# Turning the modulation rows: four plain transposes and a sum on VectorE, or products with a selecting table

## The edit

The four products with `sel_c` become four transposes with the identity, whose results fill the bank (4 x 128 columns instead of 8). VectorE reduces the four strips' columns of each turned tile to one pair of columns and then adds the bias in place.

```diff
             def turn_mod(self, l, b, bk):          # VectorE
                 self.e.wait_ge(ada_turned, n.at("ada_turned", (l, b)))
-                nc.vector.tensor_tensor(mod[:, 4 * b:4 * b + 4, :], bank[bk][:, 0:8].rearrange("p (j s) -> p j s", s=2),
-                                        bias_cols[:, l, 4 * b:4 * b + 4].unsqueeze(2).broadcast_to([P, 4, 2]), ALU.add).then_inc(mod_ready, 1)
+                cols_ = mod[:, 4 * b:4 * b + 4, :]
+                self.order(nc.vector.tensor_reduce(cols_, bank[bk][:].rearrange("p (j g c) -> p j c g", j=4, g=4)[:, :, 0:2, :], AX.X, ALU.add))
+                nc.vector.tensor_tensor(cols_, cols_, bias_cols[:, l, 4 * b:4 * b + 4].unsqueeze(2).broadcast_to([P, 4, 2]),
+                                        ALU.add).then_inc(mod_ready, 1)
                 n.put("mod_ready", ("turn", l, b))

             def turn_mod(self, l, b, bk):          # TensorE
                 self.e.wait_ge(ada_rows, n.at("ada_rows", (l, b)))
                 for i in range(4):
-                    ins = nc.tensor.matmul(bank[bk][:, 2 * i:2 * i + 2], mod_rows[:, bk % 2, i * P:(i + 1) * P], sel_c,
-                                           start=True, stop=True, skip_group_check=True)
+                    ins = nc.tensor.transpose(bank[bk][:, i * P:(i + 1) * P], mod_rows[:, bk % 2, i * P:(i + 1) * P], ident)
                 ins.then_inc(ada_turned, 1)
```

## What the kernel has to compute

```python
def modulate(h, shift, scale):
    return h * (1 + scale) + shift

def adaln(cond, w, b):
    return jnp.split(jax.nn.silu(cond) @ w + b, 6, axis=-1)

def layer(x, ctx, c, c_ctx, w_ada, b_ada, ...):
    sh1, sc1, gt1, sh2, sc2, gt2 = [m[:, None, :] for m in adaln(c, w_ada, b_ada)]
    csh1, csc1, cgt1, csh2, csc2, cgt2 = adaln(c_ctx, w_ada, b_ada)
    px = modulate(rms_norm(x, g1), sh1, sc1) @ w_in
    ...
    x = x + gt1 * mix_x
    x = x + gt2 * squared_relu_mlp(modulate(rms_norm(x, g2), sh2, sc2), w1, w2)
```

## Baseline

| | |
|---|---|
| time before, median of 3 runs | 1641.45 us (1640.12 to 1643.22) |
| profiled execution, own time | 1642.18 us |
| its span | 1640.4 us |
| PE busy | 1587.1 us (97%) |
| PEld busy | 1295.9 us (79%) |
| DVE busy | 1025.9 us (63%) |
| ACT busy | 794.2 us (48%) |
| mean granted TensorE clock | 0.989 |

### One profiled run, no edit

The page is one execution under the profiler, slowest core; times in us unless marked ns, Lnnn a source line. Parts: engine busy times, 40 slices in busy tenths (PEclk is TensorE's granted clock), DMA queues, the critical chain, the costliest instruction groups (busy, mean ns, idle before and its releaser), DMA issues.

```text
span 1640.4 us, 23516 instructions
## 1 busy us (share of the span) xinstructions
PE 1587.1 (97%) x9190; PEld 1295.9 (79%) x9190; DVE 1025.9 (63%) x1569; ACT 794.2 (48%) x1346; POOL 115.2 (7%) x130
## 2 busy tenths in 40 slices
PE   6999999999999998998999999999999999999999
PEld 3864777788888887567898878769998787799987
DVE  3636645663366327566675566868885558778863
ACT  3536624551245224565664456644454456545442
POOL 0111000000000001100000031010000011000000
PEclk8999999999999999999999999999999999999999
DMA  9438533883367433575998689436665596346653
GB/s 347 151 108 281 214 91 123 276 272 107 103 229 278 149 90 92 175 262 182 327 316 284 211 273 309 142 104 178 182 183 190 180 330 210 103 142 182 189 183 115
DMA packets 201005, 322.41 MB, mean 197 GB/s; under 512 B 14576, under 2 KB 100864, under 8 KB 200768
## 3 DMA queue, kind: packets, MB, share of 16 engines
q1 hardware_dynamic: 192992, 293.51, 55.7%
q0 software_dynamic: 7680, 27.34, 4.6%
q10 hardware_dynamic: 224, 0.07, 0.0%
HBM read 298.27 MB, written 22.61 MB: 196 GB/s over the span
## 4 chain that ended last, share of the span: by engine, by line
PE 90%; DVE 4%; DMA 2%; ACT 2%; issue 1%; POOL 1%; SPq 0%; POOLq 0%; DVEq 0%; ACTq 0%
PE bank L2047 54%; PE pair_bank L2047 21%; PE bank L2116 2%; PE bank L2339 1%; PE bank L2319 1%; PE pair_bank L2308 1%; PE pair_bank L2359 1%; PE bank L2249 1%; PE bank L2133 1%; PE bank L2581 1%; DMA raw<-in_w_ada 1%; PE bank L2143 1%; DMA raw<-in_w_mlp 1%; PE bank L2229 1%; DVE w_lo L1467 1%
## 5 line engine op out<-in xcount | busy, mean ns | idle before, releaser
L1467 DVE TENSOR_TENSOR w_lo<-raw,w_hi 128x1024 fp32r<-128x1024 f32 (+1 forms) x374 | 447.7, 1219 | 287.3 <-ACT w_hi L1101 285.5
L1101 ACT CAST w_hi<-raw 128x1024 fp32r<-128x1024 f32 (+2 forms) x416 | 428.0, 1044 | 390.9 <-PE bank L2047 284.4
L2047 PE MATMUL pair_bank<-act_hi,w_hi 128*128 128x256 f32 (+1 forms) x736 | 231.1, 314 | 9.0 <-DVE w_lo L1467 3.4
L2047 PE MATMUL pair_bank<-act_hi,w_lo 128*128 128x256 f32 (+1 forms) x736 | 227.6, 309 | 0.0
L2047 PE MATMUL pair_bank<-act_lo,w_hi 128*128 128x256 f32 (+1 forms) x736 | 227.5, 309 | 0.0
L2047 PE MATMUL bank<-w_hi,hid_lo 128*128 128x512 f32 x560 | 221.3, 395 | 0.0
L2047 PE MATMUL bank<-w_hi,hid_hi 128*128 128x512 f32 x560 | 221.3, 395 | 0.0
L2047 PE MATMUL bank<-w_lo,hid_hi 128*128 128x512 f32 x560 | 221.3, 395 | 0.0
L2047 PE MATMUL bank<-w_hi,act_hi 128*128 128x512 f32 (+2 forms) x528 | 207.4, 393 | 4.9 <-DVE act_lo L1576 2.1
L2047 PE MATMUL bank<-w_hi,act_lo 128*128 128x512 f32 (+2 forms) x528 | 200.6, 380 | 0.0
L2047 PE MATMUL bank<-w_lo,act_hi 128*128 128x512 f32 (+2 forms) x528 | 200.5, 380 | 0.0
(11 more groups left out here) (237 smaller groups left out, 2121.9 us busy)
## 6 DMA issues: line engine op xcount, KB each, us to landing
raw<-in_w_mlp SPq DMA_DIRECT2D x128, 512.0 KB, 4.5
raw<-in_w_in SPq DMA_DIRECT2D x112, 512.0 KB, 4.3
raw<-in_w_ada SPq DMA_DIRECT2D x96, 512.0 KB, 5.9
raw<-in_w_gate SPq DMA_DIRECT2D x44, 512.0 KB, 3.7
raw<-in_w_up SPq DMA_DIRECT2D x44, 512.0 KB, 3.8
raw<-in_w_down SPq DMA_DIRECT2D x44, 512.0 KB, 3.5
split_lo<-w_lo POOLq DMA_DIRECT2D x36, 512.0 KB, 5.1
w_lo<-split_lo SPq DMA_DIRECT2D x36, 512.0 KB, 4.9
```

The costliest lines, as they stand in the source:

```text
L1101: nc.scalar.copy(hi_of(i)[:, 0:w], raw[:, i % RAW, 0:w]).then_inc(hi_ready, 1)
L1467: nc.vector.tensor_tensor(w_lo[:, i % RAW, 0:w], raw[:, i % RAW, 0:w], hi_of(i)[:, 0:w].bitcast(F32), ALU.subtract).then_inc(lo_ready, 1)
L2047: ins = nc.tensor.matmul(o, a[x], b[y], start=first and i == 0, stop=True, skip_group_check=True)
```

## Timing with the edit

New time over old: 0.9963, so close to no change.

The changed kernel takes 1635.53 us, median of 6 runs (1630.14 to 1636.43), beside 1641.51 us (1639.97 to 1643.32) for the kernel before. The ratio is 0.9963, 95% interval 0.9951 to 0.9974, which is 6.1 us less (4.3 to 8.0 us).

A forecast was written before the change was run, and what follows sets the result against it. The prediction took TensorE, busy in 97% of the span, to bound the kernel. It summed 1641.45 + 0 (TensorE) + 0.5 (VectorE's sum) = 1641.9 us, 8 in 10 between 1638.9 and 1644.9.

The forecast's parts named there:

- The clock: Whole kernel, rival in the experiments: gain comes from a different start and less time at lower clock, anywhere between 1630 and 1641 us.
- the span belongs to TensorE: Whole kernel: TensorE is busy in 97% of the span and holds 90% of the chain of waits.
- the count of records in a group of turns: TensorE's modulation groups: four records take 42.11 to 42.58 us, so eight for a group of plain turns take 0.9 us.
- 0 in all, within 1.6 us: TensorE's 16 modulation groups: each changes by 0.0 us, perhaps 0.1 either way.
- the 0.5 us for VectorE: TensorE's waits on the modulation, once at 24 us and perhaps once at 42 us: about 0.5 us.
- paced by their weights: TensorE's turns and products: weights of 128x128 set the pace, not 2 or 128 columns moved; eight records take about 0.9 us.
- The sum on VectorE: VectorE, one added reduction per group: 0.19 us plus 0.04 us wait, 3.7 us in 16 groups, most of it hidden.
- The prediction's way to a slower time: Sums delay the bank's next product and weight subtractions; all 3.7 us plus 1.6 us of slower turns arrive: 1646.8 us.
- The range of 3 us to either side: Whole kernel's time: 8 in 10 between 1638.9 and 1644.9 us, around 1641.9 us.
- a time faster by over 0.2%: Whole kernel's time: outcome faster than before by more than 0.2%, chance 0.09.

## Looking back

### Why the prediction was wrong

**The main cause of the outcome.** The change takes 64 records off TensorE, which is busy in 97% of the span: a 32-bit product with the table was two records, a plain turn is one. From the start of each group to the next row of TensorE that gives 5.6 us, and 6.1 us (4.3 to 8.0) were measured. Each side was tried alone. The turns without VectorE's sum took 5.7 us less than the kernel before, the sum alone 0.3 us more (not to be told from nothing), the turns issued twice, 128 records again, the time of before (ratio 1.0003), and products made one record each by another number type 4.3 us less. The clock is not the cause: at one and the same mean clock, 0.990, executions of the changed kernel took 1634.7 to 1636.4 us and those of the kernel before 1640.6 to 1642.9 us.

**That the span belongs to TensorE was right.** It holds 90% of the chain before and 89% after, and most of what was taken off it arrived: 6.0 us less busy time on the changed line, 6.1 us (4.3 to 8.0) less in all. It did not arrive everywhere: at 28 us TensorE waits for VectorE's weight subtraction, and start to start nothing changed there (2.21 us before, 2.20 after).

**The step that failed was the count of records in a group of turns.** The prediction said: "four records at 42.11 take until 42.58, eight therefore 0.9 us", as if a turn were two records like a product. The same mistake stands ahead of the prediction, where a turn is said to show as two records. But that row, with its four records in 0.47 us, was already a whole group of four turns: the source (`turn_x`) issues exactly four at that place. And the filler turns (`keep_busy`), which the source issues 28 at a time, stand in the trace of the kernel before as 28 records:

```profile
240.15 3.22 PE L2128 MATMUL bank<-const 128*128 128x128 f32 x28
```

So the count could be read from the trace before. In the changed kernel a group measured 0.50 us, not 0.9, against 0.91 us before. The term "0 in all, within 1.6 us" should have been about 0.4 us less for each of 16 groups, 6.4 us, and with the 0.5 us for VectorE the sum would have been near 1635.5 us. That this comes so close to the 1635.53 us measured is in part luck, as the rows give 5.6 us for the sixteen groups and not 6.4.

**That small turns and products are "paced by their weights", not by their columns, was right about the columns.** One record takes the same time to the next with 2 and with 128 columns: with the turns issued twice eight of them took 0.93 us, eight records of products 0.91. But the duration of the weight load did not set it either: loads of 141 ns (turns) and 191 ns (products) made no difference to that. What does set it is not shown. The Trainium skill, page "TensorE: Matmul & The Clock Gate", section "Part 4: PE-mode transpose", gives about 275 ns for a 128x128 turn in one kernel's context, beside a figure in isolation that it took in bf16. The trace agrees, with a mean of 279 ns for a record of a 32-bit turn, and as these records overlap, the price of one in a row is the 0.12 us from start to start.

**The sum on VectorE was sized well.** The reduction was estimated at 0.19 us and took 184 ns, and the next operation followed it 0.04 us after its end, as estimated. Most of it is hidden, as forecast. It shows at the start. VectorE's timeline of the changed kernel has reduction and bias in a row, then what TensorE waits for:

```profile
22.53 0.19 DVE L1498 TENSOR_REDUCE mod<-bank 128x8 f32<-128x32 f32 x1 [0.36 <-PE bank L2135]
22.76 0.17 DVE L1499 TENSOR_TENSOR mod<-mod,bias_cols 128x8 f32<-128x8 f32 x1
23.13 0.17 DVE L1537 TENSOR_SCALAR mscale<-mod 128x4 f32<-128x4 f32 x1 [0.20 <-DVE mod L1499]
```

TensorE's wait for the activations behind it was 0.59 us before, 0.87 us in the changed kernel, and 0.64 us with the turns but without the sum, in this order:

```profile
25.82 0.63 PE L2162 MATMUL pair_bank<-const,xn 128*128 128x128 f32 x4 [0.59 <-DVE wide L1555]
```

```profile
24.68 0.63 PE L2163 MATMUL pair_bank<-const,xn 128*128 128x128 f32 x4 [0.87 <-DVE wide L1557]
```

```profile
24.88 0.63 PE L2162 MATMUL pair_bank<-const,xn 128*128 128x128 f32 x4 [0.64 <-DVE wide L1556]
```

So the sum costs 0.23 us there. At 42 us a wait of 0.31 us for a weight subtraction appeared in the changed kernel, and with the turns but without the sum it was 0.24 us:

```profile
42.44 0.50 PE L2048 MATMUL bank<-w_hi,act_hi 128*128 128x512 f32 x1 [0.24 <-DVE w_lo L1467]
```

Most of that wait is therefore not the sum's (0.07 us): TensorE comes there sooner, and the subtraction does not. Together the sum costs 0.30 us at these two places. With the products kept and the sum added, the waits there were 0.81 us in place of 0.59 and 0.25 us in place of none, which is the forecast's half a microsecond. The total over the whole kernel is only bounded, to at most 2.0 us.

**The prediction's way to a slower time did not happen.** It had all sums and slower turns arriving at the end, 1646.8 us. The sum alone added at most 2.0 us, and the turns were faster.

**The range was too narrow.** The range of 3 us to either side took the count as certain. A doubt about whether one record or two stands behind a turn is worth 16 times 0.4 us, and would have reached 1635.5 us; instead a time faster by over 0.2% got a chance of 0.09.

### What to carry to other kernels

Before pricing an exchange of one TensorE instruction for another, divide the record counts of both forms by the number of source calls: records per call is the term, not the columns, when both are small. On a kernel bound by TensorE, a small 32-bit product that only turns or selects can be issued as plain turns, and the additions that it did on the side go to an engine with slack. Count only the places where TensorE does not wait for another engine right behind the turns: there a shorter group only makes the wait longer. A profiled execution can differ from the median by nearly as much as the change is worth (here 5.4 us of 6.1), so compare rows within a stage, and take the size from the timed runs.

### What the hardware showed that was not expected

A true 32-bit product is two records, and each of them is also slower per column than one of fp32r. In the kernel before, four records with 512 columns moved took from 701.68 to 703.60 us, 0.96 us for a product of two records; a main product in fp32r of the same width is one record, from 717.02 to 717.25 us in the kernel after, 0.23 us. The granted clock was 1.00 (2.4 GHz) in both stretches:

```profile
701.68 1.99 PE L2249 MATMUL bank<-const,proj 128*128 128x512 f32 x4
703.60 1.92 PE L2116 MATMUL bank<-raw,cond 128*32 128x512 f32 x16
```

```profile
717.02 0.40 PE L2049 MATMUL pair_bank<-w_lo,act_hi 128*128 128x512 f32 x1
717.25 0.39 PE L2049 MATMUL pair_bank<-w_hi,act_lo 128*128 128x512 f32 x1
```

The ratio is about four. The Trainium skill, page "FP8 and Floating Point Precision", section "TensorE Precision Notes", has true FP32 as four passes of the array, and the trace agrees at 512 columns. With 2 columns only the number of records is seen: 0.91 us for four products, against 0.47 us as fp32r, a ratio of 1.9.
